# A routed-expert stage with one body for two item sizes, and 2 MB transfers for the w1 and w3 columns

### What does this kernel compute?

```python
def swiglu(h, w1, w3, w2):
    return (jax.nn.silu(h @ w1) * (h @ w3)) @ w2
...
def moe_ffn(h, w_router, w1, w3, w2):
    logits = (xt @ w_router).astype(jnp.float32)
    top_v, top_i = lax.top_k(logits, TOP_K)          # TOP_K = 2 of N_EXPERTS = 8
    gates = jax.nn.softmax(top_v, axis=-1)
...
    def expert_block(args):
        xb, e = args
        return swiglu(xb, w1[e], w3[e], w2[e])       # w1, w3: 1024 x 2816, w2: 2816 x 1024
```

### What was edited?

The four loads of w1 and w3 become two, m = 0 and 1. In place of the choice between two bodies there is one, in which each part that only the second block needs stands under its own `If(tokens > P)`. The banks and the order of some operations differ as shown. Of TensorE's `e_work`, ScalarE's and VectorE's, only the new text is given (the old is printed above); lines without a mark are kept.

```diff
-e_loaded13 = [sem(f"e_loaded13_{q}") for q in range(4)]
+e_loaded13 = [sem(f"e_loaded13_{m}") for m in range(2)]
...
+e_x_bank = (4, 5, 6, 6)
...
-        def load13(q, expert, c, w, raw_free):
+        def load13(m, expert, c, w, raw_free):
             sp.wait_ge(f_lo, raw_free)
-            send13(q, expert, c, w)
-
-        def send13(q, expert, c, w):
-            sp.dma_start(e_w13[:, q, :, 0:w], moe13[q // 2][:, bass.ds(expert * KT + q % 2 * HK, HK), bass.ds(c * UFF, w)]
-                         ).then_inc(e_loaded13[q], 16)
+            send13(m, expert, c, w)
+        def send13(m, expert, c, w):
+            sp.dma_start(e_w13[:, 2 * m:2 * m + 2, :, 0:w].rearrange("p q k n -> p (q k) n"),
+                         moe13[m][:, bass.ds(expert * KT, KT), bass.ds(c * UFF, w)]).then_inc(e_loaded13[m], 16)
...
-for q in range(4):
-    load13(q, expert, 1, WIDTH[1], done + FIRST_13[q])
+for m in range(2):
+    load13(m, expert, 1, WIDTH[1], done + FIRST_13[2 * m + 1])
 for r in range(2):
     load2(r, expert, 0, WIDTH[0], done + LAST_2[r])
 with sp.Fori(2, STEPS - 1) as c:
-    for q in range(4):
-        load13(q, expert, c, UFF, done + c * PER_STEP + (q + 1 - PER_STEP))
+    for m in range(2):
+        load13(m, expert, c, UFF, done + c * PER_STEP + (2 * m + 2 - PER_STEP))
     for r in range(2):
         load2(r, expert, c - 1, UFF, done + c * PER_STEP + (r + 5 - PER_STEP))
 c = STEPS - 1
-for q in range(4):
-    load13(q, expert, c, WIDTH[c], done + (c - 1) * PER_STEP + q + 1)
+for m in range(2):
+    load13(m, expert, c, WIDTH[c], done + (c - 1) * PER_STEP + (2 * m + 2))
 for r in range(2):
     load2(r, expert, c - 1, UFF, done + (c - 1) * PER_STEP + r + 5)
 following = expert_of(i + 1)
-for q in range(3):
-    load13(q, following, 0, WIDTH[0], done + c * PER_STEP + q + 1)
+for m in range(2):
+    load13(m, following, 0, WIDTH[0], done + c * PER_STEP + (2 * m + 2))
 for r in range(2):
     load2(r, expert, c, WIDTH[c], done + c * PER_STEP + r + 5)
-load13(3, following, 0, WIDTH[0], done + c * PER_STEP + 4)
...
-if not isinstance(i, int):
-    if kk >= 2:
-        pe.wait_ge(x_lo, i * (KT // 2) + (kk - 1))
-elif kk >= 2:
-    pe.wait_ge(x_lo, kk - 1)
-b_ = bank[(4, 6)[kk % 2]]
+if kk == 3:
+    pe.wait_ge(x_lo, i * (KT // 2) + 3)
+b_ = bank[e_x_bank[kk]]
...
+def e_work(i, tokens):
     g0, done = i * STEPS, i * PER_ITEM
     def up(c, q, w, split):
+        at = [(q % 2 == 0 and kk == 0, q % 2 == 1 and kk == HK - 1) for kk in range(HK)]
+        with pe.If(tokens > P):
+            pe.wait_ge(f_lo, split)
+            if q == 2 and not (isinstance(c, int) and c == 0):
+                pe.wait_ge(gT_lo_done, g0 + c)
+            for kk in range(HK):
+                both = e_xT[:, q % 2 * HK + kk, P:2 * P]
+                b = bank[4 if q < 2 else 6]
+                mm(b[:, 0:w], both, e_w13_hi[:, q, kk, 0:w], start=at[kk][0], stop=False)
+                mm(b[:, 0:w], both, e_w13_lo[:, q, kk, 0:w], start=False, stop=at[kk][1])
+            if q == 2:
+                pe.wait_ge(part_sum, (g0 + c) * 2 + 1)
+                pe.nop()
         pe.wait_ge(f_lo, split)
+        for kk in range(HK):
+            k = q % 2 * HK + kk
+            last = three(bank[5 if q < 2 else 4][:, 0:w], e_xT[:, k, 0:P], e_xT[:, k, 2 * P:],
+                         e_w13_hi[:, q, kk, 0:w], e_w13_lo[:, q, kk, 0:w], *at[kk])
         last.then_inc(e_used13, 1)
     def down(r, w, split, first_, last_):
+        n = w // (2 * P)
+        at = [(first_ and r + kk == 0, last_ and r * n + kk == 2 * n - 1) for kk in range(n)]
+        cols_ = [slice(half * 512, (half + 1) * 512) for half in range(2)]
+        with pe.If(tokens > P):
+            pe.wait_ge(f_lo, split)
+            for kk in range(n):
+                both = e_gT[:, r * n + kk, P:2 * P]
+                for half, cs in enumerate(cols_):
+                    mm(bank[2 + half][:], both, e_w2_hi[:, r, kk, cs], start=at[kk][0], stop=False)
+                    mm(bank[2 + half][:], both, e_w2_lo[:, r, kk, cs], start=False, stop=at[kk][1])
         pe.wait_ge(f_lo, split)
+        for kk in range(n):
+            k = r * n + kk
+            for half, cs in enumerate(cols_):
+                last = three(bank[half][:], e_gT[:, k, 0:P], e_gT[:, k, 2 * P:],
+                             e_w2_hi[:, r, kk, cs], e_w2_lo[:, r, kk, cs], *at[kk])
         last.then_inc(e_used2, 1)
     def turn_g(c, w):
+        def first_block():
             for k in range(w // P):
+                last = tr(bank[7][:, k * P:(k + 1) * P], e_gate[:, 0, k * P:(k + 1) * P], ident[:])
+            return last
+        with pe.If(tokens > P):
+            for b in range(2):
+                pe.wait_ge(gu_ready[b], g0 + (c + 1))
+            first_block()
+            for k in range(w // P):
+                last = tr(bank[6][:, k * HD:(k + 1) * HD], e_gate[0:HD, 1, k * P:(k + 1) * P],
                           ident[0:HD, 0:HD])
+            last.then_inc(gT_done, 1)
+            pe.nop()
+        with pe.Else():
+            pe.wait_ge(gu_ready[0], g0 + (c + 1))
+            first_block().then_inc(gT_done, 1)
...
-pe.wait_ge(x_lo, i * (KT // 2) + (3 + q))
+pe.wait_ge(x_lo, i * (KT // 2) + (2 + 2 * q))
...
-with pe.If(tokens > P):
-    e_work(i, True)
-with pe.Else():
-    e_work(i, False)
+e_work(i, tokens)
...
-act.wait_ge(e_loaded13[q], g * 16 + 16)
+act.wait_ge(e_loaded13[q // 2], g * 16 + 16)
...
+        with act.If(tokens > P):
+            act.wait_ge(gT_done, g0 + (c + 1 + START))
+            fn(e_gT[:, 0:n, P:ITEM], bank[6][:, 0:n * HD].rearrange("p (k q) -> p k q", k=n), ACT.Copy)
         act.wait_ge(gT_done, g0 + (c + 1 + START))
+        fn(e_gT[:, 0:n, 0:P], bank[7][:, 0:w].rearrange("p (k q) -> p k q", k=n), ACT.Copy
+           ).then_inc(gT_hi_done, 1)
+    def step(c, w, w_next):
+        hi13(0, g0 + c + 1, w_next)
+        with act.If(tokens > P):
+            act.wait_ge(e_used13, (g0 + c) * 4 + (2 + START))
+            if not (isinstance(c, int) and c == 0):
+                act.wait_ge(gu_ready[1], g0 + c)
+            fn(e_part[:, 0:w], bank[4][HD:P, 0:w], ACT.Copy).then_inc(part_out, 1)
+        act.wait_ge(e_used13, (g0 + c) * 4 + (2 + START))
+        fn(e_silu[:, 0, 0:w], bank[5][:, 0:w], ACT.Silu).then_inc(silu_out[0], 1)
+        hi13(1, g0 + c + 1, w_next)
+        with act.If(tokens > P):
+            act.wait_ge(part_sum, (g0 + c) * 2 + 1)
+            fn(e_silu[0:HD, 1, 0:w], e_part[:, 0:w], ACT.Silu).then_inc(silu_out[1], 1)
+        hi13(2, g0 + c + 1, w_next)
+        with act.If(tokens > P):
             act.wait_ge(silu_out[1], g0 + (c + 1))
+            act.wait_ge(e_used13, (g0 + c) * 4 + (4 + START))
+            fn(e_part[:, 0:w], bank[6][HD:P, 0:w], ACT.Copy).then_inc(part_out, 1)
+    def full_step(c, w, w_next):
+        step(c, w, w_next)
+        hi13(3, g0 + c + 1, w_next)
+        hi2(0, g0 + c, w)
+        turned(c, w)
+        hi2(1, g0 + c, w)
+    full_step(0, WIDTH[0], WIDTH[1])
     with act.Fori(1, STEPS - 2) as c:
+        full_step(c, UFF, UFF)
+    full_step(STEPS - 2, UFF, WIDTH[-1])
+    c, w = STEPS - 1, WIDTH[-1]
     step(c, w, WIDTH[0])
     hi2(0, g0 + c, w)
     turned(c, w)
     hi2(1, g0 + c, w)
     for kk in range(KT // 2):
         e_heads_x(i + 1, kk)
+    def y_free():
+        act.wait_ge(e_used2, g0 * 2 + (2 * STEPS + START))
+        act.wait_ge(y_added, i * 32 + Y_0)
+        act.wait_ge(slots_taken, i + 1)
+    with act.If(tokens > P):
+        y_free()
         for half in range(2):
+            fn(e_y[0:HD, 1, half * 512:(half + 1) * 512], bank[2 + half][HD:P, :], ACT.Copy)
+        act.nop()
+    with act.Else():
         act.sem_inc(part_out, 2 * STEPS)
         act.sem_inc(silu_out[1], STEPS)
+    y_free()
+    fn(e_y[:, 0, 0:512], bank[0][:], ACT.Copy, scale=e_slots[:].bitcast(F32)[:, 0, 1:2]
+       ).then_inc(y_out[0], 1)
+    hi13(3, g0 + c + 1, WIDTH[0])
 for q in range(3):
     hi13(q, 0, WIDTH[0])
...
+    with dve.If(tokens > P):
+        dve.wait_ge(gT_hi_done, g0 + (c + 1))
+        tt(e_gT[:, 0:n, ITEM:2 * P], bank[6][:, 0:n * HD].rearrange("p (k q) -> p k q", k=n),
+           e_gT[:, 0:n, P:ITEM].bitcast(F32), ALU.subtract)
     dve.wait_ge(gT_hi_done, g0 + (c + 1))
+    tt(e_gT[:, 0:n, 2 * P:], bank[7][:, 0:w].rearrange("p (k q) -> p k q", k=n),
+       e_gT[:, 0:n, 0:P].bitcast(F32), ALU.subtract).then_inc(gT_lo_done, 1)
+def step(c, w, w_next, before):
+    lo13(0, before + 1, w_next)
+    with dve.If(tokens > P):
+        dve.wait_ge(part_out, (g0 + c) * 2 + 1)
+        tt(e_part[:, 0:w], bank[4][0:HD, 0:w], e_part[:, 0:w], ALU.add).then_inc(part_sum, 1)
+    lo13(1, before + 2, w_next)
     dve.wait_ge(silu_out[0], g0 + (c + 1))
     dve.wait_ge(e_used13, (g0 + c) * 4 + (4 + START))
     dve.wait_ge(gT_done, g0 + (c + START))
+    tt(e_gate[:, 0, 0:w], e_silu[:, 0, 0:w], bank[4][:, 0:w], ALU.mult).then_inc(gu_ready[0], 1)
     lo13(2, before + 3, w_next)
+    with dve.If(tokens > P):
```

(119 more changed lines are left out.)

34 lines of the change are left out of this document (removed).

### What did one profiled run look like?

How to read it: one execution, slowest core, us unless ns; L and a number is a source line. 1 busy time by engine, 2 the same in 40 slices (tenths; PEclk the granted TensorE clock), 3 DMA queues, 4 the chain that set the end, 5 groups by cost and what they waited for, 6 DMA issues and landing times.

```text
span 2384.0 us, 29685 instructions
## 1 busy us (share of the span) xinstructions
PE 2094.0 (88%) x10818; PEld 1751.6 (73%) x10819; DVE 1335.3 (56%) x1448; ACT 1099.7 (46%) x1244; POOL 216.0 (9%) x213
## 2 busy tenths in 40 slices
PE   7988996999998598798569899899989898998896
PEld 5976885888886498588448777687877786776774
DVE  4535544545444364555358654778765586555554
ACT  3443424434343334342157543667654575444543
POOL 2132001000000113200210100201000000000000
PEclk9998997999999699899779999999999999999998
DMA  8120037565652722002379855799875498645651
GB/s 184 55 62 1 1 133 273 189 198 163 225 173 75 158 81 63 1 1 71 117 281 340 285 185 185 271 329 354 315 249 185 155 386 281 225 158 187 219 186 48
DMA packets 237596, 420.09 MB, mean 176 GB/s; under 512 B 31060, under 2 KB 117152, under 8 KB 237472
## 3 DMA queue, kind: packets, MB, share of 16 engines
q1 hardware_dynamic: 231264, 405.73, 51.1%
q0 software_dynamic: 6208, 12.64, 2.2%
HBM read 407.49 MB, written 16.87 MB: 178 GB/s over the span
## 4 chain that ended last, share of the span: by engine, by line
PE 76%; DVE 8%; ACT 6%; issue 5%; DMA 3%; POOL 1%; DVEq 0%; POOLq 0%; ACTq 0%; SPq 0%
PE bank L874 18%; PE bank L875 18%; PE bank L876 18%; PE bank L1277 4%; PE bank L1278 3%; PE bank L1055 2%; PE bank L1296 2%; PE bank L1295 2%; ACT b_e_w_hi L1667 2%; DVE b_e_w_lo L2287 1%; DMA b_e_w<-in_moe_w_dram 1%; ACT b_e_w_hi L1661 1%; PE bank L1019 1%; PE bank L978 1%; PE bank L1046 1%
## 5 line engine op out<-in xcount | busy, mean ns | idle before, releaser
L2287 DVE TENSOR_TENSOR b_e_w_lo<-b_e_w,b_e_w_hi 128x2048 fp32r<-128x2048 f32 (+1 forms) x196 | 412.8, 2115 | 231.4 <-ACT b_e_w_hi L1661 231.4
L1661 ACT ACTIVATE b_e_w_hi<-b_e_w 128x2048 fp32r<-128x2048 f32 (+1 forms) x196 | 346.9, 1774 | 269.7 <-PE bank L1278 186.8
L874 PE MATMUL bank<-b_e_w_hi,b_e_xT 128*128 128x512 f32 (+1 forms) x768 | 299.7, 390 | 22.0 <-DVE b_e_w_lo L2287 14.0
L875 PE MATMUL bank<-b_e_w_lo,b_e_xT 128*128 128x512 f32 (+1 forms) x768 | 293.6, 382 | 0.0
L876 PE MATMUL bank<-b_e_w_hi,b_e_xT 128*128 128x512 f32 (+1 forms) x768 | 292.4, 381 | 0.0
L2293 DVE TENSOR_TENSOR b_e_w_lo<-b_e_w,b_e_w_hi 128x2048 fp32r<-128x2048 f32 (+1 forms) x96 | 202.3, 2112 | 89.0 <-ACT b_e_w_hi L1667 88.8
L1667 ACT ACTIVATE b_e_w_hi<-b_e_w 128x2048 fp32r<-128x2048 f32 (+1 forms) x96 | 169.5, 1772 | 131.9 <-PE bank L1296 96.3
L874 PEld LDWEIGHTS bank<-b_e_w_hi,b_e_xT 128*128 128x128 f32 x768 | 150.2, 196 | 50.9 <-DVE b_e_w_lo L2287 14.3
L874 PE MATMUL bank<-b_w_hi,b_hT_hi 128*128 128x256 f32 (+2 forms) x576 | 180.8, 314 | 2.8 <-DVE b_hT_lo L1810 2.8
L875 PE MATMUL bank<-b_w_lo,b_hT_hi 128*128 128x256 f32 (+2 forms) x576 | 181.0, 314 | 0.0
L876 PE MATMUL bank<-b_w_hi,b_hT_lo 128*128 128x256 f32 (+2 forms) x576 | 180.2, 313 | 0.0
(11 more groups left out here) (391 smaller groups left out, 4010.0 us busy)
## 6 DMA issues: line engine op xcount, KB each, us to landing
b_e_w<-in_moe_w_dram SPq DMA_DIRECT2D x244, 1024.0 KB, 6.8
b_f_w<-in_ffn_w_dram SPq DMA_DIRECT2D x92, 512.0 KB, 5.0
b_e_w<-in_moe_w_dram SPq DMA_DIRECT2D x48, 512.0 KB, 3.8
b_f_w<-in_ffn_w_dram SPq DMA_DIRECT2D x23, 1024.0 KB, 4.8
b_w_raw<-in_w_in_dram SPq DMA_DIRECT2D x6, 1552.0 KB, 6.7
b_wo_raw<-in_w_out_dram SPq DMA_DIRECT2D x8, 1024.0 KB, 7.6
b_w_raw<-in_w_in_dram SPq DMA_DIRECT2D x4, 1560.0 KB, 8.9
b_w_raw<-in_w_in_dram SPq DMA_DIRECT2D x4, 1536.0 KB, 15.4
```

Of the source, the lines that this page charges most:

```text
L874: mm(dst, ah, bh, start=start, stop=False)
L875: mm(dst, ah, bl, start=False, stop=False)
L1661: fn(e_w13_hi[:, q, :, 0:w], e_w13[:, q, :, 0:w], ACT.Copy).then_inc(f_hi, 1)
L2287: tt(e_w13_lo[:, q, :, 0:w], e_w13[:, q, :, 0:w], e_w13_hi[:, q, :, 0:w].bitcast(F32), ALU.subtract).then_inc(f_lo, 1)
```

### How long did it take before?

| | |
|---|---|
| median of 3 runs | 2381.83 us (2378.09 to 2383.13) |
| the profiled execution | 2385.61 us, its span 2384.0 us |
| granted TensorE clock over the span | 0.934 |
| busy, TensorE matmul (PE) | 2094.0 us, 88% |
| busy, VectorE (DVE) | 1335.3 us, 56% |
| busy, ScalarE (ACT) | 1099.7 us, 46% |
| weight remainders of the experts on VectorE, L2287 and L2293 | 412.8 us and 202.3 us |
| DMA, expert weights | 244 transfers of 1024 KB, 6.8 us to landing; 48 of 512 KB, 3.8 us |

### What did the forecast say?

The prediction took TensorE, busy 95.85 of 100 us in a stretch of small items, to set the expert stage's time. Its terms, -26 - 10 + 2 + 7 + 4 = -23 us, gave 2359 us, range 2338 to 2385 us.

### Faster or slower?

The edit saved 1.2% of the run time.

| | before | after |
|---|---|---|
| median | 2382.48 us (4 runs, 2378.09 to 2387.33) | 2352.43 us (4 runs, 2349.56 to 2360.37) |
| ratio | | 0.9879, 95% interval 0.9848 to 0.9909 |
| profiled execution, span | 2385.61 us, 2384.0 us | 2360.37 us, 2358.7 us |
| granted TensorE clock | 0.934 | 0.938 |

The kernel became 30 us faster, 1.2%. The profiled execution of the kernel after is the slowest of its four, so the two traces show 25 us of it.

What follows compares the result with a forecast made beforehand.

Steps and rivals of the forecast that it cites:

- the gate's wait: Large items: the next step's first "both" matmuls no longer wait for the turned gate; 26 of 29.2 us counted as gained.
- the gate product at item starts: First step of each item: gate product ahead of one weight remainder, saving 1.5 us per large item, 1 us per small, together 10.
- the new partial sum: 24 steps of large items: second projection waits until a partial sum leaves its bank, mostly covered by eight matmuls; 2 us added.
- branches: Seven branches in each of 48 steps, at 0.02 us each on TensorE; 7 us allowed.
- the 2 MB transfers: Small items: a transfer starts only when both halves are free; 0.5 us stall per item start and end, 4 us added.
- The way to the other side: Late release of 2 MB buffers starves small items, 2 us lost in each of 24 steps, 2407 us; slower by over 0.2%: 0.18.

### Why was the prediction right in its direction and size, and wrong in three of its terms?

The prediction was 2359 us, 23 us less than before: -26 for the gate's wait, -10 for the gate product at item starts, +2 for the new partial sum, +7 for branches, +4 for the 2 MB transfers. Measured were 2352.43 us, 30 us less. Of the eight items 2, 5, 7 and 8 are large (over 128 tokens, so with a second block); the others are small. Kernels with only some of the three parts say where they come from: the order of the operations with its banks, the one body with branches in place of two bodies chosen at an item's start, and the size of the w1 and w3 transfers (medians, us; the old order with one body was not run):

| | two bodies | one body |
|---|---|---|
| old order, 1 MB | 2382 | |
| old order, 2 MB | 2396 | |
| new order, 1 MB | 2343 | 2327 |
| new order, 2 MB | 2353 | 2352 |

**The main cause is the new order with its banks, 39 us with nothing else changed** (2381.87 to 2343.31 us), and 43 us beside 2 MB transfers. Over half of it is the wait of the second block's matmuls for the turned gate: a steady step of a large item went from 30.05 to 28.26 us, twelve times, 21.5 us. Putting this wait and the late turning of the gate back (alone, with the new banks kept, beside two bodies and 2 MB transfers) cost 52 us, more than the whole order had brought. The mechanism was as predicted. The term, -26 us, was somewhat too small: the 29.2 us of idle time in 16 places were taken as its whole worth, but a steady step got shorter by 1.8 us for 1.5 us idle, and the late turning held up other steps too.

**The gate product at item starts, -10 us, can't be read as such.** The waits ahead of the gate transposes are 38.0 us in the kernel after, and 38.6 us before. With the order alone they are 18.2 us in large items (23.2 before) and 3.6 us in four of the other steps (15.4 before), so the gain was there, about 17 us. With one body and 1 MB they are 18.2 and 8.2 us, 12 us less than before; with two bodies and 2 MB 18.2 and 5.9 us, 14 us less. Only one body and 2 MB transfers together took it back.

**The transfers, +4 us, were the step that failed: they cost 25 us** (2327.16 us with 1 MB, 2352.43 us with 2 MB, both with one body and the new order). The prediction saw that 1 MB more lies ahead of a weight and that DMA is at 0.92 in small items, and then took only 0.5 us for each start and end. At an item's start the last quarter is freed as the very last thing of the item before. With 2 MB the whole of the next step's w3 waits for that, and not its second half alone; ScalarE then stood 5.99 us for weights in small item 4, and the second step took 20.8 us where 16.9 us were taken with 1 MB. ScalarE's waits for weights were 122.9 us with 2 MB and 82.0 us with 1 MB. The price was not only the waiting: at the starts of the large items 2 and 5 TensorE waited 2.50 and 1.22 us for the turned gate, where it waited 0.45 and 0.43 us with 1 MB, and then had a granted clock of 0.50 for 12 and 10 us, where it was 1.00 with 1 MB. These two starts took 38.1 and 35.6 us instead of 31.0 and 30.9 us. By an estimate from these stretches (22 us at half the rate) the clock alone is 11 us of that, of 32.5 us by which the two traces differ. The profiled execution with 2 MB is 8 us above the median of its kernel, so a typical one may have less of it. The prediction had no such term. The way to the other side that the prediction named, starved small items, 2 us in each of 24 steps, was true in kind only: 11.5 us came in the second steps of three small items, and as much again at the starts of two large ones. The Trainium skill (DMA: Bandwidth & Descriptors, section Bandwidth) advises transfers of at least 1 MiB and lists a better rate for 16 MB than for 1 MB. The trace agrees on the rate as far as it goes: 2048 KB took 9.0 us from issue to landing and 1024 KB 7.3 us (medians). It didn't pay here: both sizes meet the advice, and the lateness of the buffer decided.

**The branches, +7 us, have the other sign together with what they save.** They cost 0.2 us in a steady large step (28.26 to 28.45 us) and nothing in a small one (16.8 us in both). But one body took 16 us off at 1 MB (2343.31 to 2327.16 us). With the new order and two bodies TensorE stood some 8 us at the start of each of the three items that follow a large one, and four or five instruction packets came in just then; with one body neither is there, and the three starts are 26 us shorter, of which other steps gave back some 12 us. In the kernel before, the stall was 6.9 and 7.1 us at two of these starts and absent at the third, where the packets came further apart. That the fetch of code is what stopped the engine is inferred from this coincidence, as no run changed the fetch by itself. The Trainium skill (Runtime: NRT & Kernel Launch, section Instruction fetch mechanics) says that a taken branch whose target lies outside the window of loaded pages has to wait for a DMA fetch of the target page, in blocks of 16 KiB. The trace agrees on packets of 16 KB on an instruction queue, but a change of body alone is not what goes with the stall: the items that follow a small one change the body too and stood 0.6 us at most there (2.8 us once in the kernel before), and item 8, the last one, follows a large one and stood 8.1 us. Which jump it is stays open. With 2 MB transfers one body was worth nothing (2353.2 and 2352.43 us): with the stall TensorE comes 8 us later to the step whose weights are late and no longer waits for them, and the starts of the large items 2 and 5 took 33.2 and 31.4 us with two bodies instead of 38.1 and 35.6 us.

**The partial sum, +2 us, came as 7.9 us**, 1.98 us in each large item's last step, and none in the 20 others. The eight matmuls that cover the sum have 256 columns there instead of 512.

So the sum was near the truth by luck in part, because wrong terms offset each other: -39 us for the order (predicted -34, with the partial sum), -16 us for the body (predicted +7), +25 us for the transfers (predicted +4). -39 - 16 + 25 = -30 us. The shares hang on the order in which the parts are put in: with the transfers first they are by the same table +14 us, then -43 us for the order and -1 us for the body. The order is the main gain either way.

### What carries over to other kernels?

A change of several parts should be timed in parts: here one of the three cost 25 us, and leaving it out gives 2327 us instead of 2352 us. Joining two transfers makes the first wait for the later of two buffers and the last byte of both, so look at where the buffer of the second half is freed, above all at the borders of loops, before counting anything saved. Two gains that shorten the same stretch don't add up, and stalls of one engine hide late transfers: removing one shows the other. Look at the granted clock behind a wait that got longer: here it cost more than the wait. When putting a wait back as an experiment, put back the work ahead of it too.

### What did the runs show of the hardware that was not expected?

- Two bodies of an item, chosen at its start, led to 86 instruction packets of 16 KB on one queue, 51 with one body. With the new order and 1 MB transfers TensorE stood 8.2, 8.2 and 8.1 us at the three starts behind a large item with two bodies, and not with one.
- Seven branches on TensorE in a step of 76 matmuls and transposes added nothing to its 16.8 us, and 0.2 us to a large step of 28.26 us.
- A stall of 4.43 us was followed by matmuls 0.42 us apart (the lower clock), one of 1.50 us in the middle of a large item by matmuls at the full rate. But one of 1.22 us at the start of a large item, between short transposes, was followed by 10 us at the lower clock. So the length of one stall didn't decide it.
- Where TensorE waited for the turned gate ahead of all matmuls of a step, these waits were 94.7 and 13.0 us, and the time rose by 126 us, more than they add.
